# The first projection on an input without its norm's factor, and the factor put on four finished banks

## What was changed

The four groups abreast of "qkv" take h times gain, without the factor. ScalarE rounds these chunks from h itself (`first_act`), VectorE makes the low parts with `late_lo`, both between the squares and the additions of the norm. The passes are in a new order: within a step all four high passes, then the four low-input passes of the chunk before, then its four low-weight passes, each with a wait of its own. The norm's sum stands among them, in front of group 3's pass over chunk 4, as one step, in the fourth misc bank; the factor goes to `r_sb`. VectorE then rewrites the input with the factor (`rewrite`, ScalarE's part `rewrite_hi`) for groups 4 and up, and multiplies the four finished banks. SyncE's loads of the input now alternate with the first slabs. ScalarE loads the eight gains first, then, between its roundings, identity, ones and the rest of `vec`. The keep-warm matmuls of the start become one row of 32 on zeros. The banks of groups 4 to 11 are dealt anew, and counts of semaphores further on move by eight.

```diff
-        LAST_APART = ("pre0", "post0", "post1", "post2", "pre5")
+        LAST_APART = ("post0", "post1", "post2", "pre5")
...
-            bank_of[START["qkv"][1] + c] = (7, 0, 1, 2, 3)[(c - 4) % 5]
+            bank_of[START["qkv"][1] + c] = (6, 7, 0, 1, 2, 3, 6, 7)[c - 4]
...
+            load_x(0)
             for s in range(NSLABS):
                 if s >= RAWS:
                     sp.wait_ge(*split_of(s - RAWS))
                 sp.dma_start(raw[:, s % RAWS, :, :], t["weights"][s]).then_inc(w_loaded[s % RAWS], 16)
+                if s == 0:
+                    load_x(1)
+                if s == 1:
+                    load_x(2)
+                    load_x(3)
...
+            def dense_first(name, row, row_at):
+
+                tile, g0 = START[name]
+                for i in range(DC + 1):
+                    if i < DC:
+                        pe.wait_ge(u_part, i + 1)
+                    for m in range(4 if i < DC else 0):
+                        if (m, i) == row_at:
+                            sum_most(row, misc[3])
+                        first = mm(psum[bank_of[g0 + m]][:, :], high(tile + 4 * i + m), u_hi[:, i, :],
+                                   start=(i == 0), stop=False)
+                        if m == 0 and i >= 2:
+                            first.then_inc(u_read, 1)
+                    if i >= 1:
+                        pe.wait_ge(u_ready, i)
+                    for m in range(4 if i >= 1 else 0):
+                        s, j = divmod(tile + 4 * (i - 1) + m, SLAB)
+                        mm(psum[bank_of[g0 + m]][:, :], w_hi[:, s % SPLITS, j, :], u_lo[:, i - 1, :],
+                           start=False, stop=False)
+                    for m in range(4 if i >= 1 else 0):
+                        before = tile + 4 * (i - 1) + m
+                        last = mm(psum[bank_of[g0 + m]][:, :], low(before), u_hi[:, i - 1, :],
+                                  start=False, stop=(i == DC))
...
+            def warm_up(n):
+
+                pe.wait_ge(pool_step, 3)
+                zero = gb_rows[:, 0:P].bitcast(F32)
+                for _ in range(n):
+                    mm(misc[0][:, 0:P], zero, zero, start=True, stop=True)
...
-            pe.wait_ge(id_loaded, 32)
-
-            stay_busy(14)
-            sum_most("pre0", misc[2])
-            sum_last("pre0")
-            stay_busy(10)
+            warm_up(32)
...
-            dense("qkv", u_hi, u_lo, (u_ready, 0), length_sum)
+            dense("qkv", u_hi, u_lo, after=length_sum, row="pre0", row_at=(3, 4), again=DC)
...
+            def first_act():
+
+                def rounded_x(c):
+
+                    f(u_hi[:, c, :], h[:, c, :], ACT.Copy, scale=V("mix_pre", c)).then_inc(u_part, 1)
+
+                nc.scalar.preload_act_table_set("natural_log_exp_and_others")
+                act.wait_ge(x_loaded[0], 32)
+                rounded_x(0)
+                rounded_x(1)
+                feed_to(1)
+                act.dma_start(ident[:, :], t["ident"]).then_inc(id_loaded, 16)
+                act.dma_start(ones[:, :], t["ones"]).then_inc(id_loaded, 16)
+                square("pre0", 0, h[:, 0, :])
+                act.wait_ge(x_loaded[1], 16)
+                rounded_x(2)
+                feed_to(2)
+                act.dma_start(vec[:, DC:NVEC], t["vec"][:, DC:NVEC]).then_inc(in_loaded, 16)
+                square("pre0", 1, h[:, 1, :])
+                square("pre0", 2, h[:, 2, :])
+                rounded_x(3)
+                square("pre0", 3, h[:, 3, :])
+                for c in range(4, DC):
+                    act.wait_ge(x_loaded[c // 2], 16)
+                    square("pre0", c, h[:, c, :])
+                    if c == 6:
+                        rounded_x(4)
+                feed_to(3)
+                for c in range(5, DC):
+                    rounded_x(c)
+                factor("pre0", misc[3], r_sb)
+                feed_to(4)
...
+            first_act()
+            rewrite_hi(0, "qkv", 0)
...
                     after_group("qkv", c)
+                    if c < 4:
+                        act.wait_ge(ux_done, DC + c + 1)
...
+            dve.wait_ge(x_loaded[0], 32)
+            late_lo(0, "mix_pre", 0)
+            late_lo(1, "mix_pre", 0)
+            dve.wait_ge(x_loaded[1], 16)
+            late_lo(2, "mix_pre", 0)
+            add_squares("pre0", 1)
+            add_squares("pre0", 2)
+            late_lo(3, "mix_pre", 0)
+            for c in range(3, DC):
                 add_squares("pre0", c)
-            for i in range(4):
-                dve.wait_ge(x_loaded[i], 16)
+            for c in range(4, DC):
+                dve.wait_ge(x_loaded[c // 2], 16)
+                late_lo(c, "mix_pre", 0)
             dve.wait_ge(in_loaded, 16)
             dve.wait_ge(id_loaded, 32)
-            norm_apply(0, "mix_pre", (0, 0))
+            inverse("pre0")
+            rewrite("mix_pre", DC, r_sb)
             TT(pair_of[:, 0:8], ident[:, 0:8], ident[:, 32:40], ALU.add)
             TT(pair_of[:, 8:12], ident[:, 64:68], ident[:, 96:100], ALU.add)
 
+            def scaled_qkv(c):
+
+                dve.wait_ge(dense_done, group_of("qkv", c))
+                out = out_bank("qkv", c)
+                TT(out[:, :], out[:, :], r_sb[:, :], ALU.mult).then_inc(ux_done, 1)
+
+            scaled_qkv(0)
             for c in range(12):
+                if c < 3:
+                    scaled_qkv(c + 1)
                 dve.wait_ge(cv_lin, c + 1)
```

More of the change, by code:

```diff
@@ L706, in used, with high, low @@
                     ins.then_inc(w_used, 1)
+            def high(tile):
+                s, j = divmod(tile, SLAB)
+                if j == 0:
+                    pe.wait_ge(w_part, s + 1)
+                return w_hi[:, s % SPLITS, j, :]
+            def low(tile):
+                s, j = divmod(tile, SLAB)
+                if j == 0:
+                    pe.wait_ge(*split_of(s))
+                return w_lo[:, s % SPLITS, j, :]
+            def dense_first(name, row, row_at):
[20 more added lines that the diff above has]
+                                  start=False, stop=(i == DC))
+                        used(last, before)
+                        if i == DC:
+                            last.then_inc(dense_done, 1)
             def wait_bank(g):
@@ L734, in dense @@
                 ahead = 4 if name in ABREAST else 0
-                if ahead:
+                if name == "qkv":
+                    dense_first(name, row, row_at)
+                    tile += ahead * k
+                elif ahead:
                     ready, k0 = k_ready
@@ L1359, in _ @@
             stay_busy(13)
-            dense("up", u_hi, u_lo, (u_ready, DC), row="pre1", row_at=(4, 4))
+            dense("up", u_hi, u_lo, (u_ready, 2 * DC), row="pre1", row_at=(4, 4))
             dense("down", a_hi, a_lo, (a_ready, 0), row="post1", row_at=(DC - 1, FC - 2))
@@ L1378, in _ @@
             stay_busy(15)
-            dense("up1", u_hi, u_lo, (u_ready, 3 * DC), row="pre2", row_at=(4, 4))
+            dense("up1", u_hi, u_lo, (u_ready, 4 * DC), row="pre2", row_at=(4, 4))
             dense("down1", a_hi, a_lo, (a_ready, FC))
-            dense("wq", u_hi, u_lo, (u_ready, 4 * DC), row="pre3", row_at=(0, 2), again=5 * DC)
+            dense("wq", u_hi, u_lo, (u_ready, 5 * DC), row="pre3", row_at=(0, 2), again=6 * DC)
             dense("wk", u_hi, u_lo)
@@ L1400, in _ @@
             dense("out", mg_hi, mg_lo, (mg_ready, 0))
-            dense("up2", u_hi, u_lo, (u_ready, 6 * DC), row="pre4", row_at=(0, 2))
+            dense("up2", u_hi, u_lo, (u_ready, 7 * DC), row="pre4", row_at=(0, 2))
             dense("down2", a_hi, a_lo, (a_ready, 2 * FC), row="pre5", row_at=(DC - 1, FC - 2))
@@ L1433, in norm_act @@
                 for c in range(DC):
[L1434 to L1441, removed]
+                    feed(layer, c)
+                    act.wait_ge(h_ready, ready + c + 1)
@@ L1458, in rewrite_hi @@
+            def rewrite_hi(k0, name, read):
                 slabs = (START[name][0] + 4 * DC - 1) // SLAB + 1
@@ L1462, in rewrite_hi @@
                     if c < DC - 2:
-                        act.wait_ge(u_read, c + 1)
+                        act.wait_ge(u_read, read + c + 1)
                     else:
@@ L1541, in _ @@
             spare_col = small[:, 253:254]
-            act.dma_start(ident[:, :], t["ident"]).then_inc(id_loaded, 16)
-            act.dma_start(ones[:, :], t["ones"]).then_inc(id_loaded, 16)
+            act.dma_start(vec[:, 0:DC], t["vec"][:, 0:DC]).then_inc(x_loaded[0], 16)
             act.wait_ge(pool_step, 3)
-            norm_act(0, 0)
-            split_hi()
+            first_act()
+            rewrite_hi(0, "qkv", 0)
             act.dma_start(masks_in[:, :, :], t["masks"]).then_inc(c_loaded, 16)
@@ L2044, in inverse @@
                 dve.wait_ge(ms_factor, NORMS.index(name) + 1)
[L2046 to L2063, removed]
             def rewrite(gain, k0, factor):
@@ L2521, in _ @@
```

(3 more changed lines are left out.)

33 lines of the change are left out of this document (12 added, 21 removed).

## The computation

```python
u = rmsnorm(h, norm_mix_pre[i])            # h * rsqrt(mean(h*h) + eps) * w
(qa, ka, va, za, ba, aa, ...) = split(u @ w_in[i])
qkv = silu(causal_dwconv(concat([qa, ka, va]), conv_w))    # four taps in time
q = l2norm(q_heads) * dk ** -0.5
k = l2norm(k_heads)
```

## Baseline

| | |
|---|---|
| median of three executions | 2181.22 us (2181.2 to 2182.42) |
| the profiled execution | 2181.9 us |
| its span, first to last instruction | 2180.1 us |
| TensorE busy | 2148.8 us (99%) |
| VectorE, ScalarE, GpSimd busy | 892.0, 877.3, 897.6 us |
| first pass of "qkv" | at 15.49 us |
| first pass of its group 4, of its group 5 | at 37.42 and 44.17 us |

### Its profile

The page is one execution under the profiler, slowest core; times in us unless marked ns, Lnnn a source line. Parts: engine busy times, 40 slices in busy tenths (PEclk is TensorE's granted clock), DMA queues, the critical chain, the costliest instruction groups (busy, mean ns, idle before and its releaser), DMA issues.

```text
span 2180.1 us, 27242 instructions
## 1 busy us (share of the span) xinstructions
PE 2148.8 (99%) x10972; PEld 1759.9 (81%) x10972; DVE 892.0 (41%) x1595; ACT 877.3 (40%) x1469; POOL 897.6 (41%) x382
## 2 busy tenths in 40 slices
PE   8999999999999999999999999999999999999998
PEld 7788877777888888788888888778788888888886
DVE  6494546446655500563332124653644132333211
ACT  6645555545444422452223232662346233222321
POOL 4332322245444543654444344143534444444432
PEclk9999999999999999999999999999999999999999
DMA  5222311232323333323233323023331333333331
GB/s 177 76 68 102 117 59 57 77 110 86 95 98 96 99 106 97 88 78 97 97 97 101 103 88 110 20 87 99 106 85 66 100 97 90 97 97 98 104 96 48
DMA packets 56142, 200.03 MB, mean 92 GB/s; under 512 B 6481, under 2 KB 7377, under 8 KB 55633
## 3 DMA queue, kind: packets, MB, share of 16 engines
q1 hardware_dynamic: 52416, 188.77, 28.2%
q10 hardware_dynamic: 3600, 9.53, 1.4%
HBM read 194.07 MB, written 2.10 MB: 90 GB/s over the span
## 4 chain that ended last, share of the span: by engine, by line
PE 90%; DVE 5%; ACT 2%; POOL 2%; DMA 1%; issue 1%; DVEq 0%; ACTq 0%; SPq 0%
PE dense L773 16%; PE dense L775 16%; PE dense L774 16%; PE misc L773 5%; PE misc L775 5%; PE misc L774 5%; PE misc L719 3%; PE misc L721 2%; PE misc L720 2%; PE dense L757 2%; PE dense L747 2%; PE dense L750 1%; POOL h L666 1%; PE dense L719 1%; PE dense L721 1%; PE dense L720 1%
## 5 line engine op out<-in xcount | busy, mean ns | idle before, releaser
L682 POOL TENSOR_TENSOR w_lo<-raw,w_hi 128x1024 fp32r<-128x1024 f32 x348 | 852.3, 2462 | 1156.3 <-ACT w_hi L1419 1133.3
L1419 ACT ACTIVATE w_hi<-raw 128x1024 fp32r<-128x1024 f32 x352 | 362.4, 1051 | 160.8 <-PE dense L775 87.3
L773 PE MATMUL dense<-u_hi,w_hi 128*128 128x512 f32 x832 | 326.8, 393 | 0.9 <-POOL w_lo L682 0.9
L775 PE MATMUL dense<-u_hi,w_lo 128*128 128x512 f32 x832 | 323.8, 389 | 0.0
L774 PE MATMUL dense<-u_lo,w_hi 128*128 128x512 f32 x808 | 314.4, 389 | 0.0
L773 PE MATMUL dense<-a_hi,w_hi 128*128 128x512 f32 x528 | 206.2, 391 | 0.0
L775 PE MATMUL dense<-a_hi,w_lo 128*128 128x512 f32 x528 | 205.4, 389 | 0.0
L774 PE MATMUL dense<-a_lo,w_hi 128*128 128x512 f32 x528 | 205.4, 389 | 0.0
L773 PEld LDWEIGHTS dense<-u_hi,w_hi 128*128 128x128 f32 x832 | 156.2, 188 | 35.0 <-issue 2.9
L775 PEld LDWEIGHTS dense<-u_hi,w_lo 128*128 128x128 f32 x832 | 156.2, 188 | 32.6
L774 PEld LDWEIGHTS dense<-u_lo,w_hi 128*128 128x128 f32 x808 | 151.7, 188 | 32.7 <-issue 1.4
(11 more groups left out here) (471 smaller groups left out, 3804.8 us busy)
## 6 DMA issues: line engine op xcount, KB each, us to landing
raw<-in_weights SPq DMA_DIRECT2D x352, 512.0 KB, 3.6
h<-in_x SPq DMA_DIRECT2D x4, 512.0 KB, 5.5
alibi<-in_alibi ACTq DMA_DIRECT2D x1, 2048.0 KB, 10.0
h<-in_x ACTq DMA_DIRECT2D x2, 1024.0 KB, 6.5
out<-result SPq DMA_DIRECT2D x8, 256.0 KB, 2.2
hn<-mqk ACTq DMA_DIRECT2D x4, 256.0 KB, 4.0
mqk<-mqk ACTq DMA_DIRECT2D x4, 256.0 KB, 3.5
masks_in<-in_masks ACTq DMA_DIRECT2D x1, 512.0 KB, 3.6
```

What stands on the lines that cost most here:

```text
L682: nc.gpsimd.tensor_tensor(w_lo[:, s % SPLITS, :, :], raw[:, s % RAWS, :, :], w_hi[:, s % SPLITS, :, :].bitcast(F32), ALU.subtract).then_in ...
L773: mm(out, hi, src_hi[:, i, :], start=(i == 0), stop=False)
L775: last = mm(out, lo, src_hi[:, i, :], start=False, stop=(i == k - 1))
L1419: f(w_hi[:, s % SPLITS, :, :], raw[:, s % RAWS, :, :], ACT.Copy).then_inc(w_part, 1)
```

## Forecast, written ahead of the run

The prediction took the ScalarE and VectorE chain of copies and squares before group 5 to bound the kernel. A 9.0 us later group 5 plus 1.7 for the clock, 10.7 on 2181.2, gave 2191.9 us; range 2186 to 2196.

## Measured

The edit hardly moved the run time (+0.47%).

The changed kernel takes 2191.62 us (median of five, 2191.1 to 2193.53), beside 2182.42 us for the kernel before on the same chip: ratio 1.0047, 95% interval 1.0036 to 1.0059, or 9.2 us slower. The profiled execution took 2191.21 us with a span of 2189.4.

A forecast was written before the change was run, and what follows sets the result against it.

The forecast's parts named there:

- What bounds the kernel: Before group 5: the ScalarE and VectorE chain of copies and squares binds, and group 5's shift moves the whole span.
- The head start: At the start of "qkv": first real matmul at 10.5 us, 5.0 sooner; four groups end at 33.2, no slab stall.
- The factor: In the first norm: TensorE's queue decides, sum starts at 20.3 us, factor at 22.6, rewriting starts at 23.0.
- The rewriting: On VectorE before group 4: 16 instructions, 11.3 us plus five GpSimd hold-ups of 2.0, 21.3 us, ending at 44.3.
- What hangs on it: Behind the rewriting: first copy at 45.2 us, second square ends at 52.5, group 5 starts 9.0 us later.
- The clock: On group 5: TensorE's idleness halves its clock once, costing 1.7 us; bounds 0 and 3.4.
- The sum: Over the whole kernel: 9.0 for the late group 5 plus 1.7 for the clock, 10.7 us, giving 2191.9 by the median.
- (a): Rival at the rewriting: VectorE is not held up, rewriting ends at 34.8, 2180.7 us, no change; chance 0.11.
- (b): Rival at group 5: the chain of squares doesn't bind, TensorE keeps 4.1 us, 2177.1 us; chance 0.03.
- (c): Rival at the warm-up: slow passes last to 15.0 us, work starts no sooner, 2196.0 us; chance 0.06.

The follow-up runs named there:

- e3: The changed kernel with every length sum one group later on TensorE, none between groups 4 and 5: 2184.63 us.
- e5: The changed kernel with length sums spread over later groups and slabs 6 and 7 rounded behind the copies of groups 1 and 2: 2180.45 us.
- e10: The changed kernel, unedited, profiled once more in one execution: 2193.43 us.
- e1: The changed kernel with slabs 6 and 7 rounded, and so split by GpSimd, only behind the second square: 2187.52 us.
- e2: The changed kernel with GpSimd's splits of slabs 3 to 7 cut to eight columns of one tile, most low parts left out: 2181.14 us.
- e7: The changed kernel with the rewriting's factor in a PSUM bank and a second Exp writing r_sb for the banks: 2188.5 us.
- e4: The changed kernel with keep-warm matmuls on TensorE in the waits of group 4 and ahead of the first two length sums: 2190.45 us.
- e8: The changed kernel with the edits of e5 and e7 together: 2178.7 us, ratio 0.9986 to the kernel before.

## Looking back

### Why the forecast held, step by step

- **What bounds the kernel.** It said that the path to group 5 runs through the chain of copies and squares, not through TensorE. e3 shows it: with the sums out of the way the same late chain costs 6.3 us less. That what happens to group 5 happens to the whole span held only roughly: 9.9 us at group 5's first pass, 11.5 at the gate rows, 9.3 and 11.6 at the end of the two pairs.
- **The head start.** First pass 10.95 (forecast 10.5), the groups abreast end at 33.73 (33.2), without a stall at a slab. From the first warm-up pass to the first real one it was 9.44 us, against 8.9 by my pace. That is within what an execution does to it: the same 64 passes took 8.83 us in e5 and 10.02 in e10.
- **The factor.** TensorE's place in line did decide: the sum ran from 20.81 (20.3) and the factor was there at 23.2 (22.6). VectorE's low parts ended at the same moment, at 23.4, because the split of slab 2 (from 18.27 to 20.83) had held up the first of them, so in this execution the start at 23.35 (23.0) has two causes. In e10 they can be told apart: VectorE waited 0.81 us for the factor and started at 23.69.
- **The rewriting.** 21.5 us, ending at 44.87 (forecast 21.3 and 44.3). The five hold-ups came to 9.4 us, 1.2 to 2.2 each, where five of 2.0 were forecast, and a wait of 0.9 for ScalarE that the forecast did not have made up for it: the mechanism was right, the closeness of this term partly luck. e1 gives 2.05 us for a split, e2 10.1 for all five. The Trainium skill's rule ("SBUF — State Buffer", section "SBUF: two separate sides") is right about who is held up: 2.73 to 2.77 us with two SBUF tiles as inputs, and 0.75 in e7 with one of them in PSUM. By its letter the instruction would run its whole 0.7 us behind the split; here, as in the earlier trace rows, 0.54 to 0.55 passed, so the 1.0 us that this would have added did not come. Of the old norm's eight multiplies, which the prediction has all beside running splits, three began while one ran (at 16.0, 21.27 and 24.09); the reading stands on these.
- **What hangs on it.** First copy 45.73 (45.2), second square ends at 52.92 (52.5), 9.4 us later than before (9.0). The half microsecond is what the start of the rewriting (0.35) and the rewriting itself (0.2) were late.
- **The clock.** 2.1 us by the trace and 2.0 by e4 (forecast 1.7); it fell twice, but the first fall, from about 40.5 to 47, lies ahead of the 3.08 us wait for the first square, which takes up what it costs.
- **The sum.** 11.5 us at the gate rows where 10.7 was forecast, each term short by a few tenths. The profiled pair then differs by 9.3 at its end for a reason that the sum did not have: the fall of the clock at "w_o", which I had counted as part of the kernel before, comes and goes. That the medians differ by 9.2 may have the same reason, but this is not shown. And the median of 2191.62 lies so near the forecast of 2191.9 partly by luck: the 10.7 was added to 2181.2, while the kernel before measured beside it took 2182.42, so the difference was forecast 1.5 us too large. Against the 2181.57 and 2181.72 of the kernel before in the later runs, on other chips, it would be about 10.
- **The rivals.** (a) fell with five hold-ups in the trace; it is what e2 makes, with its time as worked out, within the noise. (b) is the nearest to e5 and e8, but needs the sums moved, which the change doesn't do. (c) fell with the first pass at 10.95.

### What to carry to other kernels

Before a head start is priced, look for what waits at the next hand-over: a TensorE that stands behind another engine's chain there gives the gain back, and a queue entry that waits for that chain (here two length sums) can be moved behind work that is ready. When a loop on VectorE with two SBUF operands is moved to a new place, count the GpSimd splits that run beside it and charge each with what a twin loop in the same trace shows, here 2 us. And look for every link: late slabs alone gave back 3.4 us and moved sums 6.3, together 10.3, so that of the remedies that leave nothing out only the two together made the change stop costing time.

### What was not expected of the hardware

The clock falls after about 2 us of idleness in some executions and not in others of the same kernel: after 2.15 us but not after 2.64 in the kernel before, after 2.01 us but not after 1.84 in the changed one; among the edits it fell after 1.93 us in e8 and not after 2.16 in e7. In e8 it also fell at 183 us, where TensorE had not waited longer than 0.25 us for 10 us. The cold pace of the first matmuls varies too: the same 28 passes from the start took 4.93 us in one execution of the kernel before and 6.14 in the other, which moved its gate rows from 104.88 to 106.00. A local difference of 1 us between two single profiles says nothing here.

And the GpSimd splits pay as well: in the kernel before, with VectorE idle from 31 to 37, three in a row took 7.12 us (from 31.07), and beside the rewriting of the changed kernel 8.39.
